# A hybrid attention layer on 8 cores: own tokens in quarters, the first projection ahead of the norm, first loads in one hardware queue

## The edit

- The own tokens are loaded, squared and split in four parts of two 128-row blocks each, where there were two parts of four.
- TensorE begins with the projection sk, and the sum of squares (rstd) comes after it.
- SyncE's queue begins with w_0, the parameters and w2, then the own tokens; constants, both first column tiles, both first row tiles and the rest follow in it between weights. Only the positions stay in GpSimd's queue.
- The first loads have semaphores of their own, since a tile's first load and its later ones now come from different queues; three pairs of semaphores are merged to make room.
- All four lists are new from end to end: the same steps in another order.

```diff
+OWN_PARTS = 4
 ORDER = {
     "sp": """
-        own0 w_0 own1 w_1 w_2 wkl0 wkl1 w_3 w_4 wkl2 wkl3 w_5 wlow w_6 window masks w_7
+        w_0 params w2 own0 own1 own2 own3 w_1 consts cols0b cols0a wkl0 wkl1 w_2 wkl2 w_3 w_4 cols1 rows0 wkl3
+        w_5 w_6 rows1 wlow w_7 masks window
     """.split(),
     "loads": """
-        params w2 consts pos cols0b cols0a cols1 rows1 rows0
+        pos
     """.split(),
     "pe": """
-        rstd sk sv sq0 Ka_0 sq1 rope_sq0 Kb_0 Ka_1 rcol rope_sq1 lowT_0 Kb_1 pre_0 sq2 lowT_1 rope_sk sq3 pre_1
...
+        sk rstd sv sq0 Ka_0 rcol rope_sq0 sq1 Kb_0 Ka_1 lowT_0 Kb_1 pre_0 sq2 lowT_1 sq3 pre_1 cum_0 low KXa_0
...
-        span8 KXc_13 KXa_13 KXb_13 KXd_13 vC pv2 S0 S1 intra1 intra0 win1 win0
+        span7 KXb_13 KXa_13 span8 KXc_13 KXd_13 pv2 S0 S1 vC win0 win1 intra0 intra1
     """.split(),
     "act": """
-        h0 w_0 square0 w2 square1 h1 w_1 sine w_2 cols_0 wkl0 rstd sk cols_1 wkl1 w_3 rows_0 wkl2 sq0 wkl3 w_4
...
+        h0 w_0 h1 w2 square0 h2 h3 square1 w_1 square2 square3 wkl0 cols_0 sk wkl1 w_2 wkl2 rstd w_3 sine cols_1
...
     """.split(),
     "dve": """
-        h_lo0 tables w_0 rope h_lo1 w_1 rstd w_2 wkl0 cols_0 newton sv wkl1 w_3 cols_1 wkl2 sine wkl3 rope_sq0
...
+        h_lo0 w_0 h_lo1 h_lo2 h_lo3 w_1 rope wkl0 rstd w_2 wkl1 newton cols_0 sv tables w_3 wkl2 cols_1 w_4 wkl3
...
+    def own_part(part):
+
+        return slice(part * KD // OWN_PARTS, (part + 1) * KD // OWN_PARTS)
...
-        elif item in ("own0", "own1"):
-            half = int(item[3])
-            ks = slice(half * KD // 2, (half + 1) * KD // 2)
+        elif item.startswith("own"):
+            part = int(item[3])
+            ks = own_part(part)
             queue.dma_start(xo[:, ks], t_in["x_own"].rearrange("p (k n) -> p k n", k=KD)[:, ks]
-                           ).then_inc(sem(f"xo_load{half}"), 16)
+                           ).then_inc(sem(f"xo_load{part}"), 16)
...
-                        pe.wait_ge(sem("xo_sq"), 2 * k // KD + 1)
+                        pe.wait_ge(sem("xo_sq"), OWN_PARTS * k // KD + 1)
...
-                        pe.wait_ge(sem("h_lo"), 2 * k // KD + 1)
+                        pe.wait_ge(sem("h_lo"), OWN_PARTS * k // KD + 1)
```

More of the change, by code:

```diff
@@ L104 @@
 NO_PRODUCTS = STATE + [w + n for w in ("exp", "norm") for n in "012"] + """
-    square0 square1 newton h0 h1 h_lo0 h_lo1 rope sine gate_w lowb q_first diff levels0 levels1 levels2 levels3 mult times0 times1 times2 times3
+    square0 square1 square2 square3 newton h0 h1 h2 h3 h_lo0 h_lo1 h_lo2 h_lo3 rope sine gate_w lowb q_first diff levels0 levels1 levels2 levels3 mult times0 times1 times2 times3
     """.split()
@@ new lines @@
+        KXc_0 rope_sk KXb_0 KXd_0 rope_sq1 rope_sq3 Ka_2 cum_1 k0 Kb_2 score1_0 KXb_1 KXa_1 KXc_1 rope_sq2
+        lowT_2 KXd_1 pre_2 k1 Ka_3 cum_2 q1 Kb_3 score0 lowT_3 KXb_2 pre_3 KXa_2 KXc_2 KXd_2 Ka_4 Kb_4 cum_3 q0
+        KXb_3 KXa_3 svT0 KXc_3 lowT_4 KXd_3 pre_4 score1_1 Ka_5 Kb_5 svT2 r1 lowT_5 cum_4 pre_5 r0 KXb_4 KXa_4
+        gk KXc_4 KXd_4 cum_5 Ka_6 Kb_6 KXc_5 KXb_5 KXa_5 KXd_5 r2 lowT_6 v0 pre_6 Ka_7 turn0 Kb_7 r3 cum_6
+        lowT_7 v1 KXb_6 KXa_6 pre_7 KXc_6 KXd_6 v2 cum_7 v3 Ka_8 Kb_8 svT1 KXc_7 lowT_8 KXa_7 pre_8 KXb_7 KXd_7
@@ new lines @@
+        turn11 Ka_9 cum_8 Kb_9 span0 KXc_8 KXb_8 lowT_9 KXa_8 pre_9 KXd_8 turn10 Ka_10 cum_9 Kb_10 vA pv1
+        lowT_10 KXc_9 KXb_9 pre_10 score2_0 KXa_9 KXd_9 vB pv0 cum_10 score2_1 Ka_11 Kb_11 KXa_10 span1 lowT_11
+        pre_11 KXc_10 KXb_10 span2 KXd_10 Ka_12 span3 cum_11 Kb_12 KXb_11 KXc_11 KXa_11 KXd_11 lowT_12 turn20
+        pre_12 Ka_13 span4 Kb_13 turn21 cum_12 lowT_13 pre_13 span5 KXc_12 KXa_12 span6 KXb_12 cum_13 KXd_12
+        span7 KXb_13 KXa_13 span8 KXc_13 KXd_13 pv2 S0 S1 vC win0 win1 intra0 intra1
@@ new lines @@
+        w_4 rcol sq0 rows_0 wkl3 w_5 Kb_0 rows_1 lowT_0 Kb_1 sq1 pre_0 cols_2 gate_w ghi_0 sq2 lowT_1 cum_0
+        pre_1 sq3 w_6 ghi_1 w_7 cum_1 w_8 rows_2 Kb_2 w_9 cols_3 lowT_2 lowb pre_2 ghi_2 w_10 cum_2 rows_3 w_11
+        Kb_3 cols_4 lowT_3 pre_3 ghi_3 cum_3 exp0 rows_4 Kb_4 cols_5 svT0 lowT_4 pre_4 ghi_4 w_12 rows_5 svT2
+        Kb_5 lowT_5 w_13 cum_4 pre_5 cols_6 ghi_5 gk w_14 cum_5 exp1 rows_6 Kb_6 lowT_6 cols_7 w_15 v0 pre_6
+        turn0 ghi_6 rows_7 Kb_7 w_16 cum_6 lowT_7 cols_8 w_17 pre_7 ghi_7 v1 diff cum_7 v2 cols_9 rows_8 Kb_8
@@ L154 @@
+        lowT_8 svT1 pre_8 v3 ghi_8 levels0 cum_8 turn11 rows_9 cols_10 Kb_9 lowT_9 pre_9 ghi_9 levels1 cum_9
+        turn10 rows_10 Kb_10 cols_11 lowT_10 vA pv1 pre_10 levels2 ghi_10 vB pv0 levels3 cum_10 rows_11 Kb_11
+        cols_12 lowT_11 pre_11 ghi_11 exp2 cum_11 rows_12 Kb_12 cols_13 lowT_12 pre_12 turn20 ghi_12 rows_13
+        Kb_13 turn21 lowT_13 cum_12 pre_13 w_18 ghi_13 cum_13 w_19 sums pv2 mix S0 vC S1 silu
     """.split(),
     "dve": """
-        h_lo0 tables w_0 rope h_lo1 w_1 rstd w_2 wkl0 cols_0 newton sv wkl1 w_3 cols_1 wkl2 sine wkl3 rope_sq0
@@ new lines @@
+        w_5 Kb_0 sine rope_sq0 Kb_1 rows_0 pre_0 gate_w rows_1 glo_0 cols_2 cum_0 low pre_1 w_6 glo_1 rope_sk
+        rope_sq1 w_7 rope_sq3 cum_1 k0 w_8 score1_0 Kb_2 cols_3 w_9 rows_2 pre_2 glo_2 rope_sq2 cum_2 q_first k1
+        w_10 q1 Kb_3 cols_4 pre_3 score0 glo_3 rows_3 cum_3 w_11 Kb_4 q0 rows_4 cols_5 pre_4 score1_1 glo_4 lowb
+        Kb_5 w_12 cum_4 w_13 r1 r0 pre_5 cols_6 glo_5 rows_5 cum_5 w_14 gk Kb_6 norm0 cols_7 r2 pre_6 w_15 glo_6
+        Kb_7 rows_6 cum_6 norm1 w_16 r3 w_17 pre_7 glo_7 rows_7 cols_8 cum_7 mult Kb_8 rows_8 cols_9 pre_8
@@ L166 @@
+        levels0 glo_8 times0 cum_8 levels1 levels2 Kb_9 span0 cols_10 pre_9 glo_9 rows_9 cum_9 levels3 Kb_10
+        times1 cols_11 score2_0 pre_10 glo_10 rows_10 cum_10 score2_1 Kb_11 span1 cols_12 pre_11 times2 span2
+        rows_11 glo_11 span3 cum_11 norm2 Kb_12 rows_12 cols_13 pre_12 times3 glo_12 span4 Kb_13 rows_13 cum_12
+        span5 pre_13 glo_13 span6 cum_13 span7 span8 sums mix w_18 w_19
     """.split(),
@@ L420, in bank, with loaded @@
         return own[:, BANK[item], :]
+    def own_part(part):
+        return slice(part * KD // OWN_PARTS, (part + 1) * KD // OWN_PARTS)
+    def loaded(name, i):
+        return sem(f"{name}_load{i % 2}"), 16 * (i // 2)
     def rows_of(par):
@@ L459, in first_load @@
             queue.dma_start(xc[0][0][:, ks], t_in["x_cols"][0].rearrange("p (k n) -> p k n", k=KD)[:, ks]
-                            ).then_inc(sem(("xc_load0", "x0_load")[half]), 16)
+                            ).then_inc(sem(f"x0_load{half}"), 16)
         elif item == "cols1":
             queue.dma_start(xc[1][0][:], t_in["x_cols"][1].rearrange("p (k n) -> p k n", k=KD)
-                            ).then_inc(sem("xc_load1"), 16)
+                            ).then_inc(sem("x1_load"), 16)
         elif item in ("rows0", "rows1"):
             u = int(item[4])
-            queue.dma_start(xr[u][0][:], t_in["x_rows"][u]).then_inc(sem(f"xr_load{u}"), 16)
+            queue.dma_start(xr[u][0][:], t_in["x_rows"][u]).then_inc(sem(f"xr_first{u}"), 16)
         elif item == "consts":
@@ L902, in raise_ @@
                 elif c == 1:
-                    pe.wait_ge(sem("x1_msq"), 1)
+                    pe.wait_ge(sem("msq"), 2)
                 else:
@@ L973, in prefix @@
                             ks = slice(half * KD // 2, (half + 1) * KD // 2)
-                            act.wait_ge(sem(("xc_load0", "x0_load")[half]), 16)
+                            act.wait_ge(sem(f"x0_load{half}"), 16)
                             act.activation(xc[0][1][:, ks], xc[0][0][:, ks], ACT.Copy).then_inc(sem("xc_hi"), 1)
                     else:
-                        act.wait_ge(sem(f"xc_load{u}"), 16 * (i // 2 + 1))
+                        act.wait_ge(*(loaded("xc", i) if i > 1 else (sem("x1_load"), 16)))
                         act.activation(xc[u][1][:], xc[u][0][:], ACT.Copy).then_inc(sem("xc_hi"), 1)
                 elif name == "rows":
-                    act.wait_ge(sem(f"xr_load{u}"), 16 * (i // 2 + 1))
+                    act.wait_ge(*(loaded("xr", i) if i > 1 else (sem(f"xr_first{i}"), 16)))
                     if i >= 2:
@@ L1033, in own_step @@
                 if item == "rstd":
-                    act.wait_ge(sem("o_msq"), 1)
+                    act.wait_ge(sem("msq"), 1)
                     did(act.activation(rst[:], msq[:], ACT.Ln))
[L1037 to L1041, removed]
+                    act.activation(rst[:], rst[:], ACT.Exp, scale=-0.5).then_inc(sem("rst_exp"), 1)
+                elif item.startswith("square"):
+                    part = int(item[6])
+                    ks = own_part(part)
+                    act.wait_ge(sem(f"xo_load{part}"), 16)
                     act.activation(own_sq[:, ks], xo[:, ks], ACT.Square).then_inc(sem("xo_sq"), 1)
@@ L1045, in own_step @@
                     act.activation(wl_hi[:], wl_raw[:], ACT.Copy).then_inc(sem("wl_hi"), 1)
-                elif item in ("h0", "h1"):
-                    half = int(item[1])
```

(22 more changed lines are left out.)

## The program it belongs to

```python
def reference(x, positions, norm1_w, w_in, gla_gk_w2, gla_gk_b, gla_norm_w, swa_sinks,
              w_out, norm2_w, w_up, conv_w, conv_b, w_down, final_norm_w):
    h = rms_norm(x, norm1_w[l])
    z = h @ w_in[l]
    g_q, g_k, g_v, g_r, g_low, s_q, s_k, s_v = jnp.split(z, offsets, axis=-1)
    o_gla = gla_mixer(g_q, g_k, g_v, g_r, g_low, gla_gk_w2[l], gla_gk_b[l], gla_norm_w[l])
    o_swa = swa_sink_mixer(s_q, s_k, s_v, positions, swa_sinks[l])
    x = x + jnp.concatenate([o_gla, o_swa], axis=-1) @ w_out[l]
    x = x + conv_ffn(rms_norm(x, norm2_w[l]), w_up[l], conv_w[l], conv_b[l], w_down[l])
    return rms_norm(x, final_norm_w)
```

## The kernel as it stood

| | us |
|---|---|
| median of 3 runs | 452.03 (451.24 to 482.39) |
| the profiled execution | 451.92 |
| its span on the slowest core | 450.1 (cores 446.9 to 450.1) |
| TensorE busy | 421.9 (94%) |
| VectorE busy | 342.4 (76%) |
| ScalarE busy | 278.2 (62%) |
| granted TensorE clock, mean of each core | 0.994 to 0.999 |

### Profiler output for the unedited kernel

How to read it: one execution, slowest core, us unless ns; L and a number is a source line. 1 busy time by engine, 2 the same in 40 slices (tenths; PEclk the granted TensorE clock), 3 DMA queues, 4 the chain that set the end, 5 groups by cost and what they waited for, 6 DMA issues and landing times.

```text
span 450.1 us, 8195 instructions; the slowest of 8 cores (446.9 to 450.1 us)
## 1 busy us (share of the span) xinstructions
PE 421.9 (94%) x3146; PEld 390.6 (87%) x3146; DVE 342.4 (76%) x632; ACT 278.2 (62%) x501; POOL 52.1 (12%) x91
## 2 busy tenths in 40 slices
PE   0689999999999999999979999999999999999994
PEld 0389999989999979988959999999999999999993
DVE  0798886877877988886397689787877778778783
ACT  1986746487874786875565667555555556556543
POOL 4004022131221222220003100000000000000001
PEclk9999999999999999999999999999999999999998
DMA  7978435253512222221595746565656655655102
GB/s 204 248 257 239 128 105 186 82 201 129 177 71 93 95 95 95 95 95 49 152 316 126 241 150 186 185 189 182 178 181 186 182 177 190 185 185 186 48 0 93
DMA packets 19430, 69.34 MB, mean 154 GB/s; under 512 B 2211, under 2 KB 2355, under 8 KB 19392
## 3 DMA queue, kind: packets, MB, share of 16 engines
q1 hardware_dynamic: 14832, 52.74, 37.7%
q0 software_dynamic: 4416, 15.82, 11.1%
q10 hardware_dynamic: 144, 0.26, 0.2%
HBM read 67.77 MB, written 1.05 MB: 153 GB/s over the span
## 4 chain that ended last, share of the span: by engine, by line
PE 81%; DVE 8%; DMA 4%; ACT 3%; issue 2%; POOL 0%; DVEq 0%; ACTq 0%; POOLq 0%
PE kx_ps L578 9%; PE kx_ps L580 8%; PE kx_ps L579 8%; PE own_ps L578 8%; PE own_ps L580 8%; PE own_ps L579 8%; PE r_ps L578 4%; PE r_ps L580 4%; PE r_ps L579 4%; PE a_ps L578 4%; PE a_ps L580 4%; PE a_ps L579 4%; DMA x_rows_raw<-in_x_rows 2%; DMA params<-in_params 2%; PE own_ps L728 1%
## 5 line engine op out<-in xcount | busy, mean ns | idle before, releaser
L1266 DVE TENSOR_TENSOR w_split<-w_raw,w_split 128x1024 fp32r<-128x1024 f32 x92 | 111.9, 1218 | 2.7 <-ACT w_split L962 2.3
L962 ACT ACTIVATE w_split<-w_raw 128x1024 fp32r<-128x1024 f32 x92 | 95.7, 1048 | 0.7 <-DMA w_raw<-in_stream 0.6
L578 PE MATMUL own_ps<-h_hi,w_split 128*128 128x258 f32 (+1 forms) x320 | 91.9, 287 | 1.4 <-DVE h_lo L1382 1.4
L580 PE MATMUL own_ps<-h_hi,w_split 128*128 128x258 f32 (+1 forms) x320 | 91.2, 285 | 0.0
L579 PE MATMUL own_ps<-h_lo,w_split 128*128 128x258 f32 (+1 forms) x320 | 91.2, 285 | 0.0
L578 PEld LDWEIGHTS own_ps<-h_hi,w_split 128*128 128x128 f32 x320 | 60.4, 189 | 2.5 <-DVE h_lo L1382 1.7
L579 PEld LDWEIGHTS own_ps<-h_lo,w_split 128*128 128x128 f32 x320 | 60.4, 189 | 0.6
L580 PEld LDWEIGHTS own_ps<-h_hi,w_split 128*128 128x128 f32 x320 | 60.2, 188 | 0.0
L1211 ACT ACTIVATE conv_gate<-gate_scaled,params 128x256 f32<-128x256 f32 x22 | 13.2, 602 | 36.0 <-DVE gate_scaled L1661 36.0
L579 PE MATMUL kx_ps<-w_split,gated_hi 128*128 128x512 f32 x88 | 34.8, 395 | 0.0
L580 PE MATMUL kx_ps<-w_split,gated_lo 128*128 128x512 f32 x88 | 34.8, 395 | 0.0
(11 more groups left out here) (393 smaller groups left out, 1123.9 us busy)
## 6 DMA issues: line engine op xcount, KB each, us to landing
w_raw<-in_stream SPq DMA_DIRECT2D x92, 512.0 KB, 3.7
x_rows_raw<-in_x_rows POOLq DMA_DIRECT2D x14, 512.0 KB, 4.5
x_cols_raw<-in_x_cols POOLq DMA_DIRECT2D x13, 512.0 KB, 5.0
x_own<-in_x_own SPq DMA_DIRECT2D x2, 768.0 KB, 10.3
wkl_raw<-in_wkl SPq DMA_DIRECT2D x4, 272.0 KB, 13.3
x_cols_raw<-in_x_cols POOLq DMA_DIRECT2D x2, 256.0 KB, 16.4
masks_in<-in_masks SPq DMA_DIRECT2D x1, 512.0 KB, 7.5
final_norm<-in_final_norm_w POOLq DMA_DIRECT2D x1, 512.0 KB, 5.4
```

Source lines behind the costliest of these rows:

```text
L578: pe.matmul(dst, lhs[0], rhs[0], start=first, stop=False, skip_group_check=check)
L580: return pe.matmul(dst, lhs[1], rhs[0], start=False, stop=last, skip_group_check=check)
L962: act.activation(w_parts[slot(n)][0], w_raws[slot(n)][:], ACT.Copy).then_inc(sem("w_hi"), 1)
L1266: dve.tensor_tensor(lo, w_raws[slot(n)][:], hi.bitcast(F32), ALU.subtract).then_inc(sem("w_lo"), 1)
```

## Timing with the edit

Slower: a run takes 0.91% more time than it did.

The changed kernel takes 456.94 us (median of 4 runs, 456.5 to 457.3), the one before 452.54 in the same comparison: ratio 1.0091, 95% interval 1.007 to 1.0112, so about 4 us slower. The profiled execution has a span of 455.5 us, and its cores spread from 449.0 to 455.5 us, where those of before lay between 446.9 and 450.1.

The account below looks back on a forecast made before the run. TensorE was taken to bound the kernel; an earlier start and the removed wait save 4 to 5 us, at most 6. Taking 5 us, with nothing from the new lists, gave 447 us, range 442.5 to 452.

Parts of the forecast that it names:

- no gain and no loss from the new lists: All engines' reordered step lists: taken to cost and save nothing, total work unchanged, beside a 5 us gain from the start.
- The start: First loads and TensorE's first work: first quarter there at about 8 us, sk starting near 11.3 us, 4.4 us earlier.
- sk was priced at the wrong pace: Projection sk as TensorE's first work: 24 matmuls at 0.17 us each, waiting for the last quarter, ending near 17 us.
- The sum: End of sk and norm sum together: about 24 us after, 28.4 before, a gain of 4 to 5 us, at most 6.
- TensorE bounds this kernel, so an earlier start reaches the end: Whole run: TensorE shows hardly a wait up to 190 us, so the 4 to 5 us saved early should reach the end.
- The strongest way to the other side: SyncE's queue: if some 20% slower, wkl3, about 7.2 MB deep, delays the prefix chain; time about 456 us.
- The small waits in each tile: Each tile, within the slow-queue case: the new lists would add small waits, part of its about 456 us.

## Afterwards

### Why the prediction was wrong

The prediction was 447 us, a range of 442.5 to 452, and the kernel took 456.94: 0.9% slower than before, where a gain of 5 us was forecast. The step that failed first is "no gain and no loss from the new lists".

**The main cause is the new order of the steps behind about 30 us.** With the old order put back there on TensorE, ScalarE and VectorE, and with the new load queues, the quarters and sk in the lead kept, the kernel took 451.99 us, a ratio of 0.9999 to the kernel before, against 456.94 us and 1.0091 for the whole change. With the load queues put back and the new order kept it took 458.75 us. The order costs 4.9 us by these medians and 4.2 by the ratios. With the old order the new queues cost nothing that could be measured. The run with the old queues says less of them, as it had a loss of its own: TensorE stood for 3.8 us in the middle of sk, with the clock at 0.83 from 20 to 30 us.

**About half of it is the place of one step.** The new lists of ScalarE and VectorE split the third column tile ahead of the gate steps of the first tile. GpSimd issues that tile's load only behind the first tile's norm, so it lands at 49 us on the slowest core; ScalarE waits 2.65 us for it, and the gate steps behind it, which need nothing of it, wait too. Between 50 and 54 us TensorE works for 1.64 us of 4.00, and the next 4 us have a granted clock of 0.57 in the mean, the lower level (1.2 GHz) for 3.4 us. With only this step moved behind the gate steps, TensorE is busy for 4.00 of those 4.00 us, the clock stays at 1.00, and the time is 454.37 us, 2.5 us less. In the Trainium skill, "TensorE: Matmul & The Clock Gate", "What's actually happening", an idle array falls to 1.2 GHz; the trace agrees on the two slowest cores (0.57), while two others were busy for only 1.85 and 2.04 us of those 4.00 and kept a clock of 1.00, with spans of 452.3 us against 454.7 and 455.5.

**The rest of the order's cost, some 2.4 us, is located only roughly.** From 60 to 220 us TensorE is idle for 4.9 us on the slowest core (busy 155.09 of 160), where it was idle for 2.5 before (157.51). With the old order put back it is idle for 3.3 us there (156.71). These are mostly waits of up to 0.9 us for the small steps of each tile (low_aug, low_augT, x_cols_lo). Which swaps in the lists make them wasn't tried.

**The start: 4.4 us forecast, 1.2 us measured.** The forecast had the first quarter of the own tokens at 8 us, from the 193 GB/s of before. It came at 11.0 on the slowest core and TensorE started at 14.5 us, not at 11.3. The term that was missed is the positions: they came first in GpSimd's queue now, were issued at 1.3 us, ahead of the own tokens, and took 8.2 us to land; between 5 and 8 us the core got 82 GB/s at a DMA share of 0.88. With the positions put behind the constants it got 241 GB/s, the quarter landed at 8.1 us, TensorE started at 11.0 to 11.9 us, and the time was 454.56 us. A part of these 2.4 us may lie near 50 us, where ScalarE's wait for the third column tile was 1.7 us on that kernel's slowest core, not 2.65. In the Trainium skill, "DMA: Bandwidth & Descriptors", "Issuing engines are not separate DMA queues", loads of all engines run on the same 16 DMA engines; the trace agrees, for a load from GpSimd's queue held up those of SyncE's. The forecast had seen one queue's depth as the danger and not its neighbour.

**sk was priced at the wrong pace.** It was taken at 0.17 us a matmul, the pace that it had behind the norm sum. As TensorE's first work it ran at 0.32 us until 20 us, though the profile writes a clock of 1.00 there, and took 6.9 us. Before, the norm sum had paid that price (7.64 us, and 5.32 now). The two together took 12.1 us of TensorE in both kernels, so the error hid in the sum. The sum had slips of its own: its 17 and 7.64 us give 24.6 us for the end of both and not 24, and before the change both were done at 29.2 us and not at 28.4.

**"TensorE bounds this kernel, so an earlier start reaches the end" was wrong for the first 40 us.** VectorE was busy for 9.54 and 9.53 of 10 us from 20 to 30 and from 30 to 40 us before the change; the prediction took from the first of these rows only the rate of the DMA, and didn't look at the second. In the kernel with the new queues and the old order TensorE waited 2.0 us at 34.7 us for VectorE's split of a weight, which began at 35.44 us, against 34.94 before the change. That VectorE was late is seen; that its whole load ahead of 35 us is the reason is argued. Its list may have a part in it: 2.7 us of small tables, which VectorE had built during the norm sum before (from 15.36 us on), stood directly ahead of that split (from 32.82 us on), and no run moved them. With the positions out of the way as well the wait grew to 2.5 us, and the kernel stayed at a ratio of 0.9987 (0.9965 to 1.0008). Most of what is won at the start is lost again there. Of the rest, 1.4 us on the median of the eight cores, the slowest core kept next to nothing; in the profiled execution it had two stretches at the lower clock (0.83 from 30 to 40 us, 0.57 from 164 to 168 us), and the six cores without any took 445.8 to 448.5 us. Even without the harm of the new order, then, the change with this start was worth nothing that could be measured, not 5 us.

**What was right.** The wait of TensorE for the remainder of the own tokens (h_lo) in the middle of sk (1.4 us) did vanish, and sk with the norm sum ended 2.6 us earlier (26.6 and 29.2 us). The strongest way to the other side, one deep queue with the last block of prefix weights late and about 456 us, named nearly the measured time, but that was luck: no engine waited for those weights for more than 0.3 us on the slowest core. The small waits in each tile, which it also named, did come, but without the late queue.

**What is open.** Moving the one step and moving the positions gave 2.5 and 2.4 us alone, and the pair had a ratio of 1.0025 (1.0000 to 1.0050) where each alone had 1.005. Whether they add up can't be said from that. An order made for the earlier start, with less VectorE work ahead of 35 us and the small tables behind the weight's split first of all, wasn't tried. Why the lower clock strikes one core and not another with the same wait stays open too.

### What to carry to other kernels

Read all engines' busy time in the stretch where a gain is to arise: TensorE without waits and VectorE at 9.5 of 10 us is close to a tie, and the lead of one can be taken back by the other. When a list of steps is made anew, look for each step that waits for a load and stands ahead of steps that don't need it; one such step cost 2.5 us here, and on the two slowest cores the clock fell behind its wait. When work that filled an idle stretch (here VectorE's tables during the norm sum) is moved, look at what it now stands ahead of. A load moved out of a queue changes what runs beside the first critical load, so look at what is left alone in the other queue.

### What was not expected of the hardware

- With a load of 192 KB that repeats the same 1.5 KB for every partition beside the own tokens, the slowest core got 82 GB/s between 5 and 8 us, while the DMA engines' busy share was 0.88; with that load moved back it got 241. On the eight cores it was 82 to 200 GB/s against 220 to 265. Before the change the same load landed at 17.9 us, and the start did not wait for it. Behind the constants it didn't slow every core: from 14 to 16 us core 2 got 114 and 87 GB/s in its two microseconds, and core 0 got 311 and 284. Whether the repeated source is the reason wasn't tested.
- 2.4 us of waiting in two pieces between 50 and 53.3 us were followed by 3.4 us at half clock on the slowest core. It struck two of eight cores, and two others with about the same wait kept the full clock. The metric goes by the slowest one.
